# First layers' feed-forward: the weight sums of all seven-product pairs on GpSimd

### What does this kernel compute?

```python
def swiglu(h, w13, w2):
    a, b = jnp.split(h @ w13, 2, axis=-1)
    return (jax.nn.silu(a) * b) @ w2
...
    h = adaln_pre(x, norm_g[l, 0], mod[:, 0, 0], mod[:, 0, 1])
    x = x + 0.5 * mod[:, 0, 2] * swiglu(h, ffn1_w13[l], ffn1_w2[l])
...
    h = adaln_pre(x, norm_g[l, 2], mod[:, 2, 0], mod[:, 2, 1])
    x = x + 0.5 * mod[:, 2, 2] * swiglu(h, ffn2_w13[l], ffn2_w2[l])
```

### Which lines change?

VectorE no longer makes weight sums. GpSimd makes them for all seven-product pairs, in a loop over the pairs of the chunk; before each pair but a chunk's first it waits for the raw weights and for the split of group 3 of the seven-product pair before it (`n_split("3", q - 2)`), whose sums share the buffers. The order of the two sums of `sB` is that of GpSimd's version.

```diff
@@ VectorE
-            def sums(f, q, i):
-
-                raw, w = RW[kind(q)], 2 * TT
-                a11, a12, a22, a21 = (raw[:, n * TT:(n + 1) * TT, :] for n in range(4))
-                out, x, y, op = ((sA[:, 0:TT, :], a21, a22, ALU.add), (sA[:, TT:w, :], sA[:, 0:TT, :], a11, ALU.subtract),
-                                 (sB[:, TT:w, :], a11, a21, ALU.subtract), (sB[:, 0:TT, :], a12, sA[:, TT:w, :], ALU.subtract))[i]
-                if i == 0:
-                    dve.wait_ge(S.r_in[kind(q)], at(S.r_in[kind(q)], 16 * raw_count(f, q)))
-                    dve.wait_ge(S.q_lo, of(S.q_lo, f, 4, 3, n_split("3", q - 2)))
-                elif i != 2:
-                    dve.wait_ge(S.q_sum, of(S.q_sum, f, 4, 0, count(4, 0, q) + (0, 1, 0, 2)[i]))
-                dve.tensor_tensor(out, x, y, op).then_inc(S.q_sum, 1)
-
...
                     else:
                         if q == 1:
                             sum_low(f, sub, 3)
-                        else:
-                            for i in range(4):
-                                sums(f, q + 1, i)
                         group2(f, q + 1)
@@ GpSimd
                     if i == 0:
                         pool.wait_ge(S.r_in[kind(q)], at(S.r_in[kind(q)], 16 * raw_count(f, q)))
+                        if q not in (2, Q_A):
+                            pool.wait_ge(S.q_lo, of(S.q_lo, f, 4, 3, n_split("3", q - 2)))
                     elif i < 3:
                         pool.wait_ge(S.q_sum, of(S.q_sum, f, 4, 0, count(4, 0, q) + i))
                     pool.tensor_tensor(out, x, y, op).then_inc(S.q_sum, 1)
...
                 pool.wait_ge(S.w_lo, at(S.w_lo, ubase + 4))
-                for i in range(4):
-                    sums(2, i)
+                for q in range(2, Q_A, 2):
+                    for i in range(4):
+                        sums(q, i)
                 for q0, q1 in ((2, Q_A - 1), (Q_A, NQ - 1)):
                     if q0 > 2:
...
                         for i in range(2, 4):
                             sums(q0, i)
+                        for q in range(q0 + 2, NQ, 2):
+                            for i in range(4):
+                                sums(q, i)
```

### Where does the old version spend its time?

One profiled execution on the slowest core, in us unless ns is written; L12 is line 12 of the kernel. 1 busy time (PEld: TensorE's weight loads), 2 busy tenths in 40 slices (PEclk: granted clock), 3 DMA queues, 4 the chain that ended last, 5 costly groups with the idle time before them and its releaser, 6 DMA issues. The chain is left out here.

```text
span 3398.9 us, 51032 instructions
## 1 busy us (share of the span) xinstructions
PE 3339.1 (98%) x19816; PEld 2811.4 (83%) x19816; DVE 2262.2 (67%) x3609; ACT 1316.8 (39%) x2090; POOL 439.4 (13%) x329
## 2 busy tenths in 40 slices
PE   8999999999999999999999999999999999999999
PEld 6989877788888898987778888887888888788887
DVE  6877757658776677784765867657766525766642
ACT  5424344435333432434453523343443324443321
POOL 2000200132000300020023200121200011120002
PEclk9999999999999999999999999999999999999999
DMA  6463423113532345342201353221233332223332
GB/s 261 139 227 134 165 82 92 32 33 124 179 140 98 111 155 211 138 160 83 89 28 45 135 173 133 100 83 57 81 96 96 106 104 65 63 83 96 95 106 84
DMA packets 88629, 380.90 MB, mean 112 GB/s; under 512 B 9774, under 2 KB 10926, under 8 KB 77192
## 3 DMA queue, kind: packets, MB, share of 16 engines
q1 hardware_dynamic: 88456, 378.52, 33.2%
HBM read 376.36 MB, written 2.12 MB: 111 GB/s over the span
## 5 line engine op out<-in xcount | busy, mean ns | idle before, releaser
L1989 DVE TENSOR_TENSOR wL<-wR,wH 128x1024 fp32r<-128x1024 f32 (+2 forms) x160 | 207.9, 1299 | 195.9 <-ACT wH L1282 195.8
L1282 ACT ACTIVATE wH<-wR 128x1024 fp32r<-128x1024 f32 (+2 forms) x158 | 175.0, 1108 | 381.9 <-PE bank L3433 305.6
L3678 PE MATMUL bank<-hH,wH 128*128 128x512 f32 x640 | 272.0, 425 | 0.0
L3547 PE MATMUL bank<-gHc,wH 128*128 128x512 f32 x660 | 256.8, 389 | 0.0
L3548 PE MATMUL bank<-gHc,wL 128*128 128x512 f32 x660 | 256.8, 389 | 0.0
L3549 PE MATMUL bank<-gLc,wH 128*128 128x512 f32 x660 | 256.7, 389 | 0.0
L3680 PE MATMUL bank<-hL,wH 128*128 128x512 f32 x640 | 252.0, 394 | 0.0
L3520 PE MATMUL bank<-hH,wH 128*128 128x512 f32 x640 | 249.7, 390 | 1.2 <-DVE wL L2045 1.2
L3679 PE MATMUL bank<-hH,wL 128*128 128x512 f32 x640 | 250.8, 392 | 0.0
L3521 PE MATMUL bank<-hH,wL 128*128 128x512 f32 x640 | 249.4, 390 | 0.0
L3431 PE MATMUL bank<-hH,wH 128*128 128x512 f32 x640 | 249.0, 389 | 0.0
(11 more groups left out here) (557 smaller groups left out, 8679.9 us busy)
## 6 DMA issues: line engine op xcount, KB each, us to landing
RW<-in_ffn_wq SPq DMA_DIRECT2D x80, 1024.0 KB, 5.7
adaw<-in_ada_w SPq DMA_DIRECT2D x144, 512.0 KB, 4.4
wR<-in_w_up SPq DMA_DIRECT2D x88, 512.0 KB, 3.6
wR<-in_ffn_w SPq DMA_DIRECT2D x56, 704.0 KB, 4.2
wR<-in_w_mix SPq DMA_DIRECT2D x72, 512.0 KB, 3.6
wR<-in_w_down SPq DMA_DIRECT2D x32, 704.0 KB, 4.1
wR<-in_w_in SPq DMA_DIRECT2D x40, 512.0 KB, 3.6
ada<-in_ada_first SPq DMA_DIRECT2D x8, 1024.0 KB, 12.1
```

Of the source, the lines that this page charges most:

```text
L3547: pe.matmul(o, wh[:, k, :], gHc[:, k, c], start=k == 0, stop=False)
L3678: pe.matmul(o, wH[n][:, k, :], hH[:, k, :], start=k == 0, stop=False)
```

### How fast was the old version?

| | busy us | share of the span |
|---|---|---|
| span of the profiled execution | 3398.9 | |
| TensorE matmuls (PE) | 3339.1 | 98% |
| TensorE weight loads (PEld) | 2811.4 | 83% |
| VectorE (DVE) | 2262.2 | 67% |
| ScalarE (ACT) | 1316.8 | 39% |
| GpSimd (POOL) | 439.4 | 13% |

### What was predicted before the run?

The prediction took TensorE to bound the kernel where the change acts. It expected contention mostly absorbed by VectorE's idle time and a gain of part of the 2.8 us, giving 3397.0 us, range 3393.5 to 3406.

### What happened to the run time?

The edit hardly moved the run time (+0.2%).

The changed kernel takes 3403.86 us (median of 9 runs, 3402.59 to 3408.48) against 3397.68 us: 1.002 times the time before, 95% interval 1.0011 to 1.0029. It is slower by 6.2 us, 0.18%.

A forecast was written before the change was run, and what follows sets the result against it.

The forecast's parts named there:

- TensorE bounds the kernel, and at most 2.8 us can be gained: Whole run: TensorE waited only 1.6 and 1.2 us for paired-weight splits, so VectorE relief returns at most some 2.8 us.
- GpSimd can start more than half a cycle ahead of the need, so the sums should not come late: Moved sums: GpSimd gains 7.5 us per cycle of about 21 us, starting once raw weights land and the earlier split is done.
- Beside GpSimd's sums VectorE loses 3 to 4 us per cycle, against 2.7 saved: VectorE beside GpSimd: contention over half to two thirds of 7.5 us costs about 3 to 4 us per cycle, 2.7 saved.
- The other side that the prediction named: Slowed VectorE delivers splits or frees banks half a microsecond late in 32 pairs: about 3414 us; slower by over 0.2%: 0.19.

### Why was the prediction wrong?

**The main cause.** The kernel is slower because GpSimd's sums come late in 2 of the 32 moved pairs: pair 11, the first moved one of the second chunk, in the first feed-forward of each layer. Its raw weights are asked for behind the loads of the modulation columns and land at 237.8 us, just when they are needed. From there GpSimd takes 3.3 us for the two sums that the pair's first split rests on, VectorE had taken 1.4, and the dot product that VectorE then takes beside GpSimd's last sum grows from 1.22 to 2.31 us. TensorE waits 1.43 us where it had not waited, and 2.16 us instead of 1.1 in the second layer, where a stretch at a lower clock follows and costs another 1.5 us. With only the 8 sums of these two pairs moved to GpSimd the kernel took 3404.60 us; with only these 8 given back to VectorE and the other 120 on GpSimd, 3397.47, against 3397.91 of the kernel before in the same runs.

**"TensorE bounds the kernel, and at most 2.8 us can be gained": this held.** With the sums of the other 30 pairs on GpSimd the time was 0.9997 of that before (0.9988 to 1.0006), no gain that shows. The time taken off VectorE became idle time: where it had waited 0.25 us for TensorE, it now waits 1.36 in most pairs.

**"GpSimd can start more than half a cycle ahead of the need, so the sums should not come late": the step that failed.** That the sums do not come late holds in the usual pair, though the lead was smaller than half a cycle. This is the changed kernel's GpSimd in one of them, and VectorE's split of the first two sums (group 2; start us, us, and in brackets the idle time before):

```profile
118.95 1.29 POOL L3287 TENSOR_TENSOR sum<-RW 128x512 f32<-128x512 f32 x1 [13.51 <-DMA RW<-in_ffn_wq]
...
122.95 1.30 POOL L3287 TENSOR_TENSOR sum<-RW 128x512 f32<-128x512 f32 x1
```

```profile
127.06 1.21 DVE L2032 TENSOR_TENSOR wL<-sum,wH 128x1024 fp32r<-128x1024 f32 x1
```

GpSimd starts 8.1 us ahead of that split, in a cycle of two pairs of about 21 us, and the first two sums are done at 121.6 us, over 5 us ahead of it. But the prediction took one steady cycle for all of them and never asked when the raw weights of the first moved pair of a chunk land. With that pair's raw weights asked for 10 us earlier, and every sum on GpSimd, the kernel took 3398.58 us, 1.0004 of the kernel before (0.9995 to 1.0013). The trace of the kernel before held the warning: of its 1.6 us of waits for these splits, 1.1 us stood at just this pair of the second layer, where VectorE itself had waited 1.66 us for the raw weights. The prediction counted that wait as something to win; it marked the place that had no slack.

**"Beside GpSimd's sums VectorE loses 3 to 4 us per cycle, against 2.7 saved": too much.** The 128 sums had taken 87.8 us, and VectorE's busy time fell by only 26.5, so contention took back about 61 us, 1.9 per moved pair; 44 us of that are in the splits of the raw weights (188.2 us before, 232.1 after). GpSimd's busy time rose by 192 us, not 240, since many sums ran undisturbed at 1.29 us. In the pair shown above the sums fall where VectorE waits for TensorE, as the prediction expected, or reads PSUM.

**The other side that the prediction named, splits half a microsecond late in each of the 32 moved pairs and 3414 us: right in its direction, wrong in its place.** The loss is not spread. It is two waits, 2.5 us more than before together, and what follows the longer of them: behind the wait of 2.16 us the granted clock was 0.58 over 4 us, worth 1.5 us. The prediction had no term for that. The Trainium skill ("TensorE: Matmul & The Clock Gate", "What's actually happening") names two states of TensorE's clock, 1.2 and 2.4 GHz; a mean of 0.58 with starts 0.21 us apart, against 0.12 at the full clock, agrees, the engine having run most of that stretch at the lower one.

**The range.** The measured time lies inside the range of 3393.5 to 3406 us and within 0.2%, where the prediction put its largest chance. That is the width of the range and not its reasoning: the forecast was a gain of about 1 us, the change cost 6.2.

**What stays open.** These terms add up to 4.0 us of the 6.2, and the two traced executions differ by only 2.5. The difference lies mostly near 1670 us: TensorE waits about 2.05 us there in both kernels, and behind that wait the clock fell in the traced execution of the kernel before and not in that of the changed one (windows view of 20 us, before, then after; the third figure from the end is the granted clock):

```profile
1660.00:1680.00 20.00, 17.72 (x100) 13.41 (x98) 15.55 (x39) 9.97 (x21) 1.97 (x3) 0.91 0.23 75
...
1660.00:1680.00 20.00, 17.60 (x107) 13.66 (x107) 18.38 (x42) 11.49 (x23) 2.49 (x2) 1.00 0.17 54
```

Such drops come in some executions and not in others. The 2.2 us that the terms leave were seen in no profile. A drop behind the first layer's wait would be of the right size, an estimate from the 1.5 us above, but the one execution traced had none there. Nor need the old wait of 1.1 us be in every execution of the kernel before: with the eight sums back on VectorE, which then handles this pair as before, the traced execution did not have it.

### What carries over to other kernels?

When work moves to a slower engine, check the first round of every loop on its own: the slack of the steady cycle says nothing about a block whose load stands in a queue behind other transfers. A wait that the bottleneck engine already has at such a place is a sign that nothing may get slower there, not a gain to be collected. And time taken off an engine that is not the bottleneck is worth nothing by itself: here 120 sums changed engine without a measurable change in the time.

### What did the runs show of the hardware?

VectorE and GpSimd slowed each other only in some pairings. In the changed kernel VectorE's operation on a PSUM bank and a tile (128 x 512, at 120.62 us) took 0.69 us beside a GpSimd sum (120.32 to 121.61 us), as it had taken without one, while operations on two SBUF operands were held up: a split of 128 x 512 beside GpSimd's sum from 259.27 us took 1.78 us instead of 0.68:

```profile
120.62 0.69 DVE L2054 TENSOR_TENSOR xvs<-bank,rstd 128x512 f32<-128x512 f32 x1
...
259.78 1.78 DVE L2032 TENSOR_TENSOR wL<-RW,wH 128x512 fp32r<-128x512 f32 x1
```

GpSimd's sum took 1.29 us alone and up to 2.38 beside VectorE. This fits operations that take turns: at pair 11 of the first layer GpSimd's last sum (2.27 us) and VectorE's dot product (2.31 us) were both stretched, by about 1.0 and 1.1 us. The Trainium skill ("SBUF — State Buffer", "SBUF: two separate sides") has this rule, that a VectorE operation with two SBUF inputs and a GpSimd operation that reads SBUF exclude each other for a whole instruction; these durations agree with it.

A TensorE wait can cost more than its length, in some executions. At pair 11 the granted clock fell behind the waits of 2.16 and 2.4 us in two kernels (0.58 over the next 4 us in both), and not behind those of 1.1, 1.43 and 1.7 us. This is no threshold: behind the wait of 2.05 us near 1670 us it fell in one traced execution and not in another (0.91 and 1.00 over 20 us), and behind a wait of 1.6 us near 2445 us it fell in the trace with pair 11's sums back on VectorE (0.91 from 2440 to 2460 us) and not in that of the kernel before (1.00).
